# Moving the first layer's second half of modulations from the even mixer back to the setup

## The chip, the core and the metric

The program runs on one core of one Trainium2 chip. The metric is the device time of one execution in microseconds (us), the median of three runs.

## What is computed

A two-layer diffusion trunk runs over 128 context tokens and 512 latent tokens of width 1024, in fp32 throughout. Each layer takes six rows of modulation (shift, scale and gate, once for the mixer and once for the feed-forward part) from a conditioning vector, for two conditionings (context and latent):

```python
m = jax.nn.silu(cond) @ w_ada + b_ada            # (2, 1024) @ (1024, 6144), a matrix of its own per layer
sh1, sc1, g1, sh2, sc2, g2 = split(m, 6)
h = rms_norm(x, norm_mix) * (1 + sc1) + sh1;  x = x + g1 * mixer(h)
h = rms_norm(x, norm_ffn) * (1 + sc2) + sh2;  x = x + g2 * peer(h)
```

The mixer of layer 0 is windowed attention beside a state-space scan, that of layer 1 a gated recurrence. `peer` fetches, for every token, 128 experts' rows from two tables by index. Only the modulations bear on this change: each layer's `w_ada` is 25.2 MB.

## The kernel before

The five tiles of 128 tokens stay on the chip. The program is a row of stages, each a block in which the five engines have their own instruction lists; a block ends when all of them have ended, and the next starts then. The order around the change is `setup_phase` (L109), the norm and input projection of layer 0, `even_prepare` (L930: head norms, rotary turn, transposes, activations), `ssd_intra`, `ssd_scan` (L1158), `attention`, and then the output projection with `peer`.

**Setup.** SP issues `w_ada` tiles of 128 x 1536 (L125) and then 32 tiles of the router's weights (L129), all in order on one queue. The ring for `w_ada` has four slots (`WRING`), so load n waits until TensorE has used load n - 4. Eight loads make a group of 1536 columns, and `GROUPS = 2` of them give shift, scale and gate of layer 0's mixer. TensorE multiplies each tile with the two conditioning columns (L165), VectorE adds the bias and, for a scale, one and the norm's weight (L214, L217), and POOL's queue writes the rows to `mod_rows` in HBM (L151). The router's tiles are multiplied with the sub-keys (L175), copied out of PSUM by ScalarE (L191) and stored by ScalarE's queue (L195).

**Streamed groups.** The other 36 chunks of 256 columns are worked on during layer 0's mixer, in `LATER = 12` groups of 768 columns, eight loads of 384 KB each (L251), in a ring of six (`LRING`). `later_group` gives groups 0 to 3 to layer 0 and 4 to 11 to layer 1. Groups 0 to 4 (`IN_PREPARE`) run in `even_prepare` and 5 to 11 (`IN_SCAN`) in `ssd_scan`. TensorE's products (L262) stand between the mixer's own matmuls: in `even_prepare` the eight of a group follow the transposes (L1056, L1058) of a tile, in `ssd_scan` four follow each of the ten steps and 16 follow the last. ScalarE copies a finished group from PSUM (`later_keep`, L273) at places written out by hand: after each tile's copies and after the last Silu in `even_prepare`, and in `ssd_scan` five ahead of the output norm's statistics (L1248 to L1250) and two among them, at tiles 1 and 3. POOL adds bias and norm weight (L302, L306, L308), loads the next group's bias rows (L286, L290) and issues the stores to `mod_rows` (L316); its list ends by waiting for the stores of the last two groups.

Of the kernel before, what the change touches and what calls it, by code (L numbers as in the profile page):

```python
# [9 lines left out]
ALU = mybir.AluOpType  # L10
# [6 lines left out]
TILES = 5  # L17
# [75 lines left out]


WRING, FRING = 4, 4
GROUPS = 2
LATER = 12
IN_PREPARE, IN_SCAN = range(0, 5), range(5, LATER)
PIECE = 768
LRING = 6  # L100
UNITS = 16 * DEPTH
# [2 lines left out]
def setup_order():  # L104

    return [("w", n) for n in range(8 * GROUPS)] + [("f", f) for f in range(UNITS)]


def setup_phase(nc, m):  # L109


    s = m.sems
    seq = setup_order()
    with nc.Block() as block:
# [16 lines left out]
        @block.gpsimd  # L131
        def _(pool):
            for (dst, src) in m.const_loads:
                pool.dma_start(dst, src).then_inc(s.const.h, 16)
            for j in range(3):
                for r in range(2):
                    pool.dma_start(m.brow[32 * j + r:32 * j + r + 1, :, :],
                                   m.b_ada[0:1, :].rearrange("o (c j n) -> j o c n", j=3, n=512)[j][:, 0:GROUPS, :]).then_inc(s.const.h, 16)
            for c in range(GROUPS):
                p0 = 64 if c % 2 == 0 else 0  # L140
                pool.dma_start(m.nrow[p0:p0 + 2, c, :], m.norm_mix[0:1, c * 512:c * 512 + 512].to_broadcast([2, 512])).then_inc(s.const.h, 16)
            for l in range(DEPTH):
                pool.dma_start(m.keysT[:, l, :], m.p_keysT[l]).then_inc(s.keys.h, 16)
            pool.dma_start(m.x[:, 0, :], m.x_prompt[0]).then_inc(s.xld.h, 16)
            pool.dma_start(m.x[:, 1:, :], m.x_sample[0].rearrange("(t p) d -> p t d", p=P)).then_inc(s.xld.h, 16)
            for g in range(GROUPS):
                pool.wait_ge(s.mev.h, g + 1)
                for j in range(3):
                    n = 3 * (g % 4) + j
                    first = 12 * (g // 4) + (1, 0, 2, 4, 3, 5)[n // 2]  # L150
                    pool.dma_start(m.mod[first:first + 7:6, (n % 2) * 512:(n % 2) * 512 + 512], m.mrow[32 * j:32 * j + 2, g, :]).then_inc(s.modst.h, 16)  # L151
            pool.wait_ge(s.modst.h, 16 * 3 * GROUPS)
            pool.wait_ge(s.xld.h, 32)

        @block.tensor
        def _(pe):
            pe.wait_ge(s.cond.h, s.cond.at(48))
            nc.tensor.transpose(m.ps[7][:, 0:16], m.condr[:, :], m.ident[0:16, 0:16]).then_inc(s.condt.h, 1)
            pe.wait_ge(s.condr.h, s.condr.at(1))
            for kind, n in seq:  # L160
                if kind == "w":
                    g, k = n // 8, n % 8
                    pe.wait_ge(s.wq[n % WRING].h, 16 * (n // WRING + 1))
                    for j in range(3):
                        q = nc.tensor.matmul(m.ps[g][32 * j:32 * j + 2, :], m.condT[:, k, :], m.wa[:, n % WRING, j * 512:(j + 1) * 512],  # L165
                                             start=(k == 0), stop=(k == KC - 1))
                    q.then_inc(s.wk.h, 1)
                else:
                    pe.wait_ge(s.fq[n % FRING].h, 16 * (n // FRING + 1))
                    if n == 0:  # L170
                        pe.wait_ge(s.keys.h, 16 * DEPTH)
                    if n >= 3:
                        pe.wait_ge(s.fe.h, n - 2)
                    for k in range(KC):
                        q = nc.tensor.matmul(m.ps[2 + 2 * (n % 3) + k // 4][:, (k % 4) * P:(k % 4 + 1) * P], m.wqt[:, n % FRING, k * P:(k + 1) * P],  # L175
                                             m.keysT[:, n // 16, (n % 16) * P:(n % 16 + 1) * P], start=True, stop=True)
                    q.then_inc(s.fp.h, 1)
# [21 lines left out]
        @block.vector  # L199
        def _(dve):  # L200
            ch = Chain(dve, s.cv)
            dve.wait_ge(s.condt.h, s.condt.at(1))
            nc.vector.tensor_scalar(m.ce[:, :], m.ps[7][:, 0:16], -80.0, None, ALU.max).then_inc(s.condm.h, 1)
            dve.wait_ge(s.ce.h, s.ce.at(1))
            ch(nc.vector.tensor_scalar(m.ce[:, :], m.ce[:, :], 1.0, None, ALU.add))
            ch(nc.vector.reciprocal(m.ce[:, :], m.ce[:, :]))
            nc.vector.tensor_tensor(m.condT[:, :, :].rearrange("p k c -> p c k"), m.ce[:, :].rearrange("p (c k) -> p c k", c=2),
                                    m.ps[7][:, 0:16].rearrange("p (c k) -> p c k", c=2), ALU.mult).then_inc(s.condr.h, 1)
            dve.wait_ge(s.const.h, m.n_const)
            for g in range(GROUPS):  # L210
                dve.wait_ge(s.wk.h, 8 * (g + 1))
                for j in range(3):
                    v, n = m.mrow[32 * j:32 * j + 2, g, :], 3 * (g % 4) + j
                    q = nc.vector.tensor_tensor(v, m.ps[g][32 * j:32 * j + 2, :], m.brow[32 * j:32 * j + 2, g, :], ALU.add)  # L214
                    if n // 2 in (1, 4):
                        ch(q)
                        q = nc.vector.scalar_tensor_tensor(out=v, in0=v, scalar=1.0, in1=m.nrow[32 * j:32 * j + 2, g, :], op0=ALU.add, op1=ALU.mult)  # L217
                q.then_inc(s.mev.h, 1)
            ch.close()
# [2 lines left out]

def later_group(g):

    return (0, 12 + 3 * g) if g < 4 else (1, 3 * (g - 4))


def is_scale(chunk):
# [530 lines left out]
def off(t):  # L759

    return 0 if t == 0 else 132 + (t - 1) * P
# [168 lines left out]
def even_prepare(nc, m, out):  # L930

    s = Names()
    (s.ld, s.sq, s.rs, s.nrm, s.kvo, s.qt, s.qte, s.cmz, s.dts, s.dta, s.ca, s.cv, s.cp) = fresh(nc, m, "ld sq rs nrm kvo qt qte cmz dts dta ca cv cp", "er")
    bcast = lambda ap, n: ap.to_broadcast([P, n])
    with nc.Block() as block:
# [22 lines left out]
        def _(act):  # L958
# [25 lines left out]
            for c in range(XC):  # L984
                nc.scalar.activation(m.xc[:, c, :], m.xc[:, c, :], ACT.Silu, bias=m.cwb[:, c, CONV:CONV + 1]).then_inc(s.cmz.h, 1)
            nc.scalar.activation(m.z[:, :, :], m.z[:, :, :], ACT.Silu)
            later_keep(nc, m, act, IN_PREPARE[-1])
            act.wait_ge(s.cmz.h, XC)
            for g in range(2):
                nc.scalar.activation(m.cmz[g * 64:(g + 1) * 64, g, :], m.xc[g * 64:(g + 1) * 64, 5, :], ACT.Copy)  # L990
# [57 lines left out]
        @block.tensor  # L1048
        def _(pe):
            pe.wait_ge(s.ld.h, s.n_ld)  # L1050
            for t in range(TILES):
                pe.wait_ge(s.cp.h, t + 2)
                if t >= 2:
                    pe.wait_ge(s.qte.h, t - 1)
                for i in range(4):
                    nc.tensor.transpose(m.ps[t % 2][:, i * P:(i + 1) * P], m.qkv[:, t, i * P:(i + 1) * P], m.ident[:, :])  # L1056
                for i in range(2):
                    q = nc.tensor.transpose(m.ps[2 + t % 2][:, i * P:(i + 1) * P], m.kd[:, t % 2, i * P:(i + 1) * P], m.ident[:, :])  # L1058
                q.then_inc(s.qt.h, 1)
                if t < TILES - 1:  # L1060
                    for n in range(8 * t, 8 * t + 8):
                        later_product(nc, m, pe, n)
            for i in range(2):
                q = nc.tensor.transpose(m.ps[4][:, i * P:(i + 1) * P], m.kdc[:, i * P:(i + 1) * P], m.ident[:, :])
            q.then_inc(s.qt.h, 1)
            for n in range(8 * (TILES - 1), 8 * TILES):
                later_product(nc, m, pe, n)


def ssd_intra(nc, m):  # L1070
# [87 lines left out]
def ssd_scan(nc, m, out):  # L1158


    s = Names()
    (s.ld, s.so, s.xw, s.up, s.st, s.sto, s.ca, s.cv, s.sq, s.rs) = fresh(nc, m, "ld so xw up st sto ca cv sq rs", "ss")

    steps = [(0, 0), (0, 1)]
    for n in range(4):
        steps += [(1 + n, 0), (4 - n, 1)]
    with nc.Block() as block:
# [21 lines left out]
        @block.tensor  # L1189
        def _(pe):  # L1190
            for n, (t, d) in enumerate(steps):
                o = off(t)
                b = n % 2
                if n >= 2:
                    pe.wait_ge(s.st.h, n - 1)
                    if n == 2:
                        pe.wait_ge(s.ld.h, 80)
                    for g in range(2):
                        q = nc.tensor.matmul(m.ps[b][:, g * 256:(g + 1) * 256], m.cmz[:, g, o:o + P], m.st[:, d, :, :].rearrange("p h d -> p (h d)"), start=True, stop=True)
                    q.then_inc(s.sto.h, 1)  # L1200
                pe.wait_ge(s.xw.h, n + 1)
                nc.tensor.matmul(m.ps[2 + b][:, :], m.bmt[:, t, :], m.xw[:, b, :], start=True, stop=True).then_inc(s.up.h, 1)
                for i in range(4 * n, 4 * n + 4):
                    later_product(nc, m, pe, 8 * IN_SCAN[0] + i)
            for i in range(8 * IN_SCAN[0] + 4 * len(steps), 8 * LATER):
                later_product(nc, m, pe, i)

        @block.vector
        def _(dve):
# [31 lines left out]
        @block.scalar  # L1241
        def _(act):
            ch = Chain(act, s.ca)
            for g in IN_SCAN[:5]:
                later_keep(nc, m, act, g)
            for t in range(TILES):
                act.wait_ge(s.sq.h, t + 1)
                ch(nc.scalar.activation(m.pjunk[:, :], m.y[:, t, :], ACT.Square, accum_out=m.ss[:, t:t + 1]))  # L1248
                ch(nc.scalar.activation(m.ss[:, t:t + 1], m.ss[:, t:t + 1], ACT.Ln, scale=1.0 / DI, bias=m.eps[:, 0:1]))
                nc.scalar.activation(m.rs[:, t:t + 1], m.ss[:, t:t + 1], ACT.Exp, scale=-0.5).then_inc(s.rs.h, 1)  # L1250
                if t in (1, 3):
                    later_keep(nc, m, act, IN_SCAN[5 + t // 2])


def attention(nc, m):
# [735 lines left out]
```

## Time and profile before

| what | us |
|---|---|
| median of 3 runs (4863.12 to 4866.03) | 4863.67 |
| the profiled execution, whole | 4866.56 |
| its span, first to last instruction | 4864.8 |
| setup, start to the first load of the next stage | 137.69 |
| `even_prepare` | 317.8 to 394.6 |
| `ssd_intra` | 394.6 to 460.7 |
| `ssd_scan` | 460.7 to 548.8 |

Row lines of a timeline read: start, duration, engine, line, operation, written tile <- read tile, count of instructions merged, and in brackets the idle time before it with what ended it. PE is TensorE, DVE VectorE, ACT ScalarE; SPq, ACTq and POOL's DMA rows are issues of transfers, whose landing comes later. `work` is the arena in which most tiles lie.

### The profile page before, as it was taken

The page shows a single profiled execution, that of the slowest core. Times are in us where ns is not written, and L with a number is a line of the kernel's source. Part 1 is how long each engine was busy: PE and PEld are TensorE (multiplying, and loading weights), DVE is VectorE, ACT ScalarE, POOL GpSimd, SP SyncE. Part 2 cuts the span into 40 slices and gives each one's busy share as a digit, 9 for nine tenths or more (in the row PEclk, how much of TensorE's full clock was granted, in tenths as well). Part 3 has the DMA queues.
Part 4 walks back from the last instruction along what each step waited for, and adds up shares of the span by engine and source line. Part 5 has one row for each costly group of instructions (what it writes and reads, how often), then busy time and mean ns, then how long its engine had stood idle before and what let it go on. Part 6 is the DMA issues. An engine that isn't in the chain of part 4 may idle for free. (4 is left out here: it accounts for less than half of the span.)

```text
span 4864.8 us, 42103 instructions
## 1 busy us (share of the span) xinstructions
PE 3927.5 (81%) x12020; PEld 1822.3 (37%) x12020; DVE 3106.3 (64%) x8280; ACT 1063.9 (22%) x2840; POOL 2758.6 (57%) x2986
## 2 busy tenths in 40 slices
PE   6886797877877878877789997788878778778777
PEld 4445552322322323322356665433323223223222
DVE  0144767777777677776336666577777777776774
ACT  2112411111111111111245554111111111111111
POOL 0112327777677777777432232067777777776775
PEclk9887899999999999999899998899999999999999
DMA  9332449999999999999801101399999999999998
GB/s 383 116 118 99 166 179 405 386 409 407 387 409 404 389 405 397 400 408 409 303 23 49 48 25 38 120 365 394 403 404 392 409 404 387 409 403 388 409 409 344
DMA packets 462555, 1508.53 MB, mean 310 GB/s; under 512 B 52994, under 2 KB 102218, under 8 KB 459516
## 3 DMA queue, kind: packets, MB, share of 16 engines
q0 software_dynamic: 372832, 1347.38, 70.3%
q1 hardware_dynamic: 87196, 141.82, 8.5%
q10 hardware_dynamic: 2304, 16.78, 0.8%
q8 instruction: 88, 1.44, 0.1%
q14 instruction: 135, 1.11, 0.1%
HBM read 1484.84 MB, written 20.94 MB: 310 GB/s over the span
## 5 line engine op out<-in xcount | busy, mean ns | idle before, releaser
L720 PE MATMUL psall<-work 128*128 128x512 f32 x5120 | 2445.4, 609 | 653.6 <-DMA work<-in_p_v,idx 590.8
L528 DVE CUSTOM_DVE_ANT_0 work<-work,psall 128x1024 f32<-128x1024 f32 x1280 | 1518.3, 1218 | 853.8 <-DMA work<-in_p_u,idx 853.5
L720 PEld LDWEIGHTS psall<-work 128*128 128x128 f32 x5120 | 892.2, 190 | 2201.7 <-issue 1111.0
L441 POOL DMA_INDIRECT work<-in_p_u,idx x1280 | 1216.8, 951 | 745.3 <-issue 329.4
L449 POOL DMA_INDIRECT work<-in_p_v,idx x1280 | 1219.7, 953 | 493.0 <-issue 333.1
L629 ACT ACTIVATE work<-ident,work 128x128 f32<-128x128 f32 x1280 | 487.5, 399 | 1936.0 <-PE psall L720 1904.6
L1532 PE MATMUL psall<-work 128*128 128x512 f32 x640 | 284.3, 597 | 9.1 <-ACT work L1624 5.3
L667 PE MATMUL psall<-work 128*128 128x512 f32 x640 | 278.2, 592 | 0.0
L667 PEld LDWEIGHTS psall<-work 128*128 128x128 f32 x640 | 121.6, 190 | 153.1 <-issue 153.1
L1532 PEld LDWEIGHTS psall<-work 128*128 128x128 f32 x640 | 119.6, 192 | 145.7 <-issue 145.7
L1505 POOL TENSOR_SCALAR work<-work 128x256 f32<-128x256 f32 x40 | 33.8, 846 | 240.6 <-ACT work L1616 240.6
L619 ACT ACTIVATE work<-work 128x16 f32<-128x16 f32 x80 | 17.2, 216 | 634.8 <-DVE work L534 634.8
L1728 DVE TENSOR_TENSOR work<-psall,work 128x128 f32<-128x128 f32 x560 | 116.5, 285 | 54.8 <-ACT work L1643 54.8
L643 PE MATMUL psall<-work 128*128 128x512 f32 x320 | 141.1, 600 | 1.2 <-PEq L1456 1.2
L1514 POOL TENSOR_TENSOR work<-work 128x256 f32<-128x256 f32 x40 | 29.1, 728 | 155.3 <-ACT work L1622 155.3
L1696 DVE TENSOR_TENSOR work<-psall,ident 128x128 f32<-128x128 f32 x40 | 11.7, 292 | 164.2 <-PE psall L1585 164.2
L528 DVE DVE_READ_ACCUMULATOR2_ANT work<- 128x1 f32 x1280 | 105.2, 82 | 0.0
L1701 DVE COPY_PREDICATED work<-lmask,psall 128x128 f32<-128x128 uint8 x280 | 84.4, 301 | 30.3 <-DVE work L1701 2.3
L898 PE MATMUL psall<-work 128*128 128x512 f32 (+2 forms) x320 | 98.5, 468 | 0.0
L371 POOL TENSOR_TENSOR work<-work 128x1024 f32<-128x1024 f32 x10 | 28.9, 2916 | 115.0 <-DVE work L362 115.0
L592 ACT ACTIVATE work<-psall 128x512 f32<-128x512 f32 x40 | 23.6, 596 | 319.5 <-PE psall L667 319.5
L643 PEld LDWEIGHTS psall<-work 128*128 128x128 f32 x320 | 61.1, 193 | 76.6 <-issue 76.3
(283 smaller groups left out, 3796.5 us busy)
## 6 DMA issues: line engine op xcount, KB each, us to landing
work<-in_w_ada SPq DMA_DIRECT2D x96, 384.0 KB, 5.7
work<-in_p_u,idx POOLq DMA_INDIRECT x1280, 8.2
work<-in_p_v,idx POOLq DMA_INDIRECT x1280, 8.3
work<-in_o_w_in SPq DMA_DIRECT2D x40, 512.0 KB, 7.0
work<-in_p_w_qT SPq DMA_DIRECT2D x32, 512.0 KB, 8.1
wqk_rows<-work ACTq DMA_DIRECT2D x16, 1024.0 KB, 7.7
work<-in_w_ada SPq DMA_DIRECT2D x16, 768.0 KB, 9.9
work<-wqk_rows SPq DMA_DIRECT2D x2, 6144.0 KB, 19.4
```

The costliest lines, as they stand in the source:

```text
L441: nc.gpsimd.indirect_dma_start(m.ur[:, b, :], None, u_flat, bass.IndirectOffsetOnAxis(ap=e, axis=0)).then_inc(s.ud[b].h, 16)
L449: nc.gpsimd.indirect_dma_start(m.vr[:, b, :], None, v_flat, bass.IndirectOffsetOnAxis(ap=e, axis=0)).then_inc(s.vd[b].h, 16)
L528: nc.vector.tensor_tensor_reduce(m.ur[:, b, :], m.ur[:, b, :], m.h2p[:, :], 1.0, 0.0, ALU.mult, ALU.add, m.d16[:, j:j + 1]).then_inc(s.ufr ...
L629: nc.scalar.activation(m.dgb[:, j % DIAGS, :], m.ident[:, :], ACT.Copy, scale=m.wt[:, t % 2, i * TOPK + j:i * TOPK + j + 1]).then_inc(s.dg ...
L643: q = nc.tensor.matmul(ps[bank(t) + b][:, :], m.mixT[:, t, k, :], m.ew[:, b, k, :], start=(k == 0), stop=(k == KC - 1))
L667: q = nc.tensor.matmul(ps[(2 if t == 0 else 6) + n % 2][:, :], m.phT[:, k, :], w[:, :, k * P:(k + 1) * P], start=(k == 0), stop=(k == KC - 1))
L720: q = nc.tensor.matmul(o[:, k * 512:(k + 1) * 512], m.dgb[:, j % DIAGS, :], m.vr[:, b, k * 512:(k + 1) * 512], start=(i == 0 and j == 0), ...
L898: q = nc.tensor.matmul(m.ps[n % 8][:, 0:width], m.hT[:, k, c * P:(c + 1) * P], m.ew[:, p % 2, k, 0:width], start=(k == 0), stop=(k == KC - 1))
L1505: nc.gpsimd.tensor_scalar(m.alf[:, b, t, :], m.raw[:, x, 256:512], 0.0, None, ALU.min)
L1532: nc.tensor.matmul(ps[0][:, :], m.hT[:, k, t * P:(t + 1) * P], m.ow[:, b, k, 0:4, :].rearrange("p g n -> p (g n)"), start=(k == 0), stop=( ...
L1701: q = nc.vector.copy_predicated(m.So[:, t, :], m.lmask[:, l, :], ps[5 + r // 4][:, (r % 4) * P:(r % 4 + 1) * P])
L1728: q = nc.vector.tensor_tensor(out_v, in_v, ref, ALU.subtract)
```

## The change

The setup does four groups in place of two, and with them all of layer 0; the streamed groups are layer 1's eight, four in each stage. The setup's PSUM banks are used in turn, so the first product of a third or fourth group waits until VectorE has read the bank. The hand-placed work of the groups that are gone leaves `even_prepare` and `ssd_scan`.

```diff
-GROUPS = 2
-LATER = 12
-IN_PREPARE, IN_SCAN = range(0, 5), range(5, LATER)
+GROUPS = 4
+LATER = 8
+IN_PREPARE, IN_SCAN = range(0, 4), range(4, LATER)
...
-                pool.dma_start(m.nrow[p0:p0 + 2, c, :], m.norm_mix[0:1, c * 512:c * 512 + 512].to_broadcast([2, 512])).then_inc(s.const.h, 16)
+                pool.dma_start(m.nrow[p0:p0 + 2, c, :], (m.norm_mix, m.norm_ffn)[c // 2][0:1, c % 2 * 512:c % 2 * 512 + 512].to_broadcast([2, 512])).then_inc(s.const.h, 16)
...
                     pe.wait_ge(s.wq[n % WRING].h, 16 * (n // WRING + 1))
+                    if k == 0 and g >= 2:
+                        pe.wait_ge(s.mev.h, g - 1)
...
-                        q = nc.tensor.matmul(m.ps[g][32 * j:32 * j + 2, :], ...
+                        q = nc.tensor.matmul(m.ps[g % 2][32 * j:32 * j + 2, :], ...
...
-    return (0, 12 + 3 * g) if g < 4 else (1, 3 * (g - 4))
+    return 1, 3 * g
...
             nc.scalar.activation(m.z[:, :, :], m.z[:, :, :], ACT.Silu)
-            later_keep(nc, m, act, IN_PREPARE[-1])
...
-                if t < TILES - 1:
+                if t in IN_PREPARE:
                     for n in range(8 * t, 8 * t + 8):
                         later_product(nc, m, pe, n)
...
-            for n in range(8 * (TILES - 1), 8 * TILES):
-                later_product(nc, m, pe, n)
...
-                for i in range(4 * n, 4 * n + 4):
+                for i in range(4 * n, min(4 * n + 4, 8 * len(IN_SCAN))):
                     later_product(nc, m, pe, 8 * IN_SCAN[0] + i)
-            for i in range(8 * IN_SCAN[0] + 4 * len(steps), 8 * LATER):
-                later_product(nc, m, pe, i)
...
-            for g in IN_SCAN[:5]:
+            for g in IN_SCAN:
                 later_keep(nc, m, act, g)
...
-                if t in (1, 3):
-                    later_keep(nc, m, act, IN_SCAN[5 + t // 2])
```

VectorE's addition (L214) reads the bank `g % 2` in the same way.

## Rows read from the trace of the kernel before

**Rows 1.** The page, 40 equal slices of 121.6 us: GB/s moved by DMA.

```profile
GB/s 383 116 118 99 166 179 405 386 409 407 387 409 404 389 405 397 400 408 409 303 23 49 48 25 38 120 365 394 403 404 392 409 404 387 409 403 388 409 409 344
```

**Rows 2.** Windows: stretch, length, busy us (instructions) by engine, clock, DMA share, GB/s.

```profile
0.00:137.40 137.40, 90.26 (x609) 62.15 (x609) 6.24 (x12) 35.07 (x66) 11.39 (x25) 0.98 0.95 372
30.00:36.00 6.00, 3.76 (x12) 0.20 (x12) 2.73 (x4) 0.00 (x0) 0.56 (x2) 1.00 1.02 416
45.00:49.00 4.00, 2.29 (x15) 0.24 (x18) 0.00 (x0) 0.00 (x0) 0.00 (x0) 1.00 0.96 382
```

**Rows 3.** Timeline of the setup: TensorE's products, VectorE's eviction, and the setup's end.

```profile
36.90 1.88 PE L165 MATMUL psall<-work,condT 128*2 128x512 f32 x6 [1.44 <-DMA work<-in_w_ada]
43.05 1.03 PE L165 MATMUL psall<-work,condT 128*2 128x512 f32 x6 [0.67 <-DMA work<-in_w_ada]
48.72 1.03 PE L165 MATMUL psall<-work,condT 128*2 128x512 f32 x6 [0.86 <-DMA work<-in_w_ada]
51.29 1.39 DVE L214 TENSOR_TENSOR work<-psall,work 2x512 f32<-2x512 f32 x2
133.34 0.33 ACTq L195 DMA_DIRECT2D wqk_rows<-work  x1
137.69 1.27 SPq L333 DMA_DIRECT2D work<-mod_rows  x3
```

**Rows 4.** Timeline of the preparation's end: ScalarE, POOL, and the next stage's first matmul.

```profile
367.33 1.62 POOL L286 DMA_DIRECT2D work<-in_b_ada  x3 [0.29 <-POOL work L308]
374.54 1.15 ACT L273 ACTIVATE work<-psall 2x256 f32<-2x256 f32 x3 [0.22 <-DMA mod_rows<-work]
380.86 1.56 POOL L316 DMA_DIRECT2D mod_rows<-work  x3 [0.29 <-POOL work L302]
384.86 1.13 ACT L273 ACTIVATE work<-psall 2x256 f32<-2x256 f32 x3
387.51 1.28 ACT L991 ACT_TABLE_LOAD   x1
388.72 1.56 POOL L316 DMA_DIRECT2D mod_rows<-work  x3 [0.29 <-POOL work L302]
394.70 1.09 PE L1085 MATMUL psall<-ident,work 128*128 128x128 f32 x4 [14.90 <-PEq L935]
```

**Rows 5.** Timeline at a stage's end without POOL: last copy, next stage's first issue.

```profile
460.00 0.69 DVE L1129 COPY work<-psall 128x512 f32<-128x512 f32 x1 [7.18 <-PE psall L1110]
460.96 1.42 SPq L1172 DMA_DIRECT2D work<-in_state_ssd  x2
```

**Rows 6.** Timeline of the scan's last steps and end: VectorE, ScalarE, POOL, TensorE.

```profile
512.06 1.56 POOL L286 DMA_DIRECT2D work<-in_b_ada  x3 [0.29 <-POOL work L302]
514.29 0.69 DVE L1220 TENSOR_TENSOR work<-psall,work 128x512 f32<-128x512 f32 x1 [0.90 <-PE psall L1199]
517.82 0.69 DVE L1234 TENSOR_TENSOR work<-work 128x512 f32<-128x512 f32 x1
518.61 0.69 DVE L1235 TENSOR_TENSOR work<-work 128x512 f32<-128x512 f32 x1
518.72 2.29 POOL L302 TENSOR_TENSOR work<-work 2x256 f32<-2x256 f32 x2 [3.57 <-ACT work L273]
519.41 1.02 DVE L1236 TENSOR_TENSOR work<-work 128x512 f32<-128x512 f32 x1
532.60 3.79 DVE L1239 SCALAR_TENSOR_TENSOR work<-work,rs 128x512 f32<-128x512 f32 x4
537.45 1.15 ACT L273 ACTIVATE work<-psall 2x256 f32<-2x256 f32 x3 [6.51 <-PE psall L262]
540.05 0.75 DVE L1239 SCALAR_TENSOR_TENSOR work<-work,rs 128x512 f32<-128x512 f32 x1 [3.66 <-ACT rs L1250]
541.67 1.56 POOL L316 DMA_DIRECT2D mod_rows<-work  x3 [0.29 <-POOL work L302]
548.92 0.98 PE L1291 MATMUL psall<-work 128*128 128x128 f32 x3 [11.53 <-PEq L1167]
```

More of the change, by code:

```diff
@@ L163, in _ @@
                     pe.wait_ge(s.wq[n % WRING].h, 16 * (n // WRING + 1))
+                    if k == 0 and g >= 2:
+                        pe.wait_ge(s.mev.h, g - 1)
                     for j in range(3):
-                        q = nc.tensor.matmul(m.ps[g][32 * j:32 * j + 2, :], m.condT[:, k, :], m.wa[:, n % WRING, j * 512:(j + 1) * 512],
+                        q = nc.tensor.matmul(m.ps[g % 2][32 * j:32 * j + 2, :], m.condT[:, k, :], m.wa[:, n % WRING, j * 512:(j + 1) * 512],
                                              start=(k == 0), stop=(k == KC - 1))
@@ L213, in _ @@
                     v, n = m.mrow[32 * j:32 * j + 2, g, :], 3 * (g % 4) + j
-                    q = nc.vector.tensor_tensor(v, m.ps[g][32 * j:32 * j + 2, :], m.brow[32 * j:32 * j + 2, g, :], ALU.add)
+                    q = nc.vector.tensor_tensor(v, m.ps[g % 2][32 * j:32 * j + 2, :], m.brow[32 * j:32 * j + 2, g, :], ALU.add)
                     if n // 2 in (1, 4):
```

## The prediction, made before the changed kernel was run

> **What bounds the kernel now.** The first view is the page's row of slices: most of the span moves 365 to 409 GB/s, and only slices 2 to 6 and 21 to 26, the two mixers, stay far below [rows 1]. The change touches the first slice, the setup, and slices 3 to 5, where the mixer of layer 0 receives the streamed groups. The second view is the windows. The setup lives by its transfers: its DMA share is 0.95 over 137.4 us, and 1.02 at 416 GB/s in one stretch of it [rows 2]. More bytes there are more time. The third view is the timeline at the ends of the two mixer stages, since a stage lasts as long as its last engine. In the preparation that is POOL: ScalarE copies group 4 out of PSUM at 384.86, after its Silus, POOL adds the bias and issues the stores from 388.72 to 390.28, and the next stage's first matmul comes 4.4 us behind, at 394.70 [rows 4]. In the scan, VectorE's last line is over at 540.80, POOL issues its last stores from 541.67 to 543.23, and the next stage starts at 548.92, 5.7 us behind [rows 6]. So what the change saves is read from those two tails, and what it costs from the setup's pace.
>
> 0.2% of the time is 9.7 us; a measurement of this kernel can hardly tell less from no change.
>
> **Setup: cost.** Added are 16 loads of 768 KB (16 x 786432 = 12.58 MB), with 96 matmuls on TensorE, eight instructions on VectorE, and on POOL's queue two norm rows and six stores. Three loads in a row landed at the pace of TensorE's starts, 43.05 to 48.72, which is 5.67 / 3 = 1.89 us or 416 GB/s [rows 3]. I take this price, because these are the same loads from the same ring after the other queues' loads have gone: 16 x 1.89 = **+30.2 us**. At the windows' rates the same bytes cost 32.9 us (382, the window around those loads, share 0.96) and 33.8 us (372, the setup's mean) [rows 2]. So the bounds are 30.2 and 33.8.
>
> The rest adds nothing. A tile's six matmuls take 1.03 us on TensorE, under the 1.89 us between loads; earlier they took 1.88 us, with 1.44 us of waiting ahead of them [rows 3]. If it fell back to that pace it would just keep up. The new wait stands ahead of group 2's first product, and behind it on TensorE stand all further products and the router's matmuls. It asks for VectorE's reading of group 0, over long before. For group 3 it asks for group 1, whose reading ended at 52.68 [rows 3], while group 3's first product comes at about 48.72 + 9 x 1.89 = 65.7. VectorE and POOL idle in the setup (6 and 11 busy us of 137) [rows 2], and the last rows go out some 50 us before the setup's end, which ScalarE's last router store sets [rows 3]. SP's 16 issues are in order ahead of the router's loads; that delay is the 30.2 us itself.
>
> **Preparation: gain.** Group 4 goes: eight loads, 48 matmuls, one `later_keep`, its bias and store issues. The four groups before it keep their places, and the two stages' groups bring scale rows in the same number. So nothing ahead of ScalarE's keep at 374.54 moves. Then ScalarE's list is the longest. It ended at 388.79 (table load, 387.51 + 1.28); without the keep of 1.13 us, and without the 0.22 us that the keep before it waited for a store that now goes out 1.62 us earlier (POOL no longer loads group 4's bias at 367.33 ahead of it), it ends at 387.44 [rows 4]. A stage that ends with a compute engine hands over in 0.27 us: 460.69 to 460.96 [rows 5]. The next stage starts at 387.71 instead of 394.70: **-7.0 us**. Next late is POOL: its last stores are those issued until 382.42, now until 380.80, and with the longer tail of 5.7 us it is done at 386.5. Without the 1.62 us it would be 388.1 and the gain 6.6; if the keep's place on ScalarE gives nothing back it is 5.9.
>
> **Scan: gain.** Seven groups become four, so 24 loads and 144 matmuls go, and steps 8 and 9 have no products. Term by term, from the timeline [rows 6]. VectorE's wait of 0.90 us for L1199 in the last step goes, since no product stands ahead of that matmul: 0.9. The five rounds of L1234 to L1236 took 517.82 to 532.60, 14.8 us. Until POOL began its next additions at 518.72, one operation followed another after 0.79 to 0.80 us and took 0.69; the L1236 that followed, with POOL adding, took 1.02. POOL now has nothing left there, because the fourth group's stores take the place of the bias issues at 512.06, so five rounds are 5 x (0.79 + 0.80 + 0.69) = 11.4: 3.4. The five L1239 ended at 540.80, 8.2 us after 532.60, since ScalarE stood in a keep until 538.60 before the last tile's statistics; at 0.75 each they are 3.75: 4.45. A tile's statistics take about 1.45 us (the last keep ended at 538.60, L1239 was released at 540.05), so they are done before VectorE has worked off its first four. POOL's tail from 540.80 to 548.92 goes but for 0.27: 7.85. Sum **-16.6 us**: attention begins at 532.3. POOL, next late, would be done by 513.6 + 5.7 = 519.3, TensorE before. If the slow VectorE operations are not POOL's doing, the 3.4 falls away and the L1239 stay at 3.79 / 4 = 0.95 each (3.45 gained instead of 4.45): 12.2. So the bounds are 12.2 and 16.6.
>
> **Sum.** 30.2 - 7.0 - 16.6 = **+6.6 us**. The profiled execution took 4866.56, 1.76 beside its span and 2.9 above the median; with the sum it would be 4873.2. On the median of 4863.67 it is **4870.3 us**, 0.14% more. With every bound at its bad end it is 33.8 - 5.9 - 12.2 = +15.7. Nothing later hangs on it: the rows that the feed-forward part of layer 0 needs are written earlier, those of layer 1 still long before use.
>
> **Rivals.** First, slower: the four-slot ring does not keep the transfers dense when nothing else is queued. At first POOL's loads of the tokens and keys filled gaps, and around the last loads the router's tiles did, yet the share there was 0.96 at 382 GB/s [rows 2]. The place is the 16 new loads, the price 33.8 us at the setup's mean, the time 4863.67 + 33.8 - 23.6 = 4873.9; it decides from 33.3 us, or 2.08 us a load. Against it speak the measured 1.89 us. The Trainium skill (DMA: Bandwidth & Descriptors, Specifications) gives a limit of about 358 GB/s for what one core draws from HBM; by that alone, as an estimate, the loads cost 35.1 us and the sum is +11.5 us, 4875.2. The 416 GB/s window speaks against that limit here [rows 2], and so does the same page's section Bandwidth, which has 425 GB/s for one core alone.
>
> Second, slower too: the scan's tail stays, because another last wait takes POOL's place. Then 7.85 us are missing and the time is 4878.1. The lists of the other engines, gone through above, leave none that late.
>
> Third, less: the setup has room. At 416 instead of 372 GB/s its 137.4 us would hold 14.5 us more of transfers; if the loads filled all of it they cost 15.7 us, and the time is 4863.67 + 15.7 - 23.6 = 4855.8, 0.16% less. Against it: the missing part lies at the start, before the first load lands, and in the last 4 us, where the last store lands [rows 3]; a load in the middle fills neither.
>
> **How the numbers follow.** The forecast gets 0.70, the first rival 0.20, the second 0.05, the third 0.05. The first two give slower, 0.25. The third gives 0.02 for faster, as it would need 2 us more, and 0.03 for the same, which with the forecast is 0.73. The range runs from 4865, some 5 us under the forecast (the runs before spread over 2.9 us, and the terms are each good to about 1 us), to 4878, which takes in the first rival and nearly the second; left out are the third and the worst sums.
>
> **What would show it.** Right: L165 goes on at 1.89 us up to about 79 us; the next stage's first load is at 168; the preparation ends with ScalarE's table load and is 7 us shorter; in the scan L1234 to L1236 take 0.7 each, VectorE is last, and the stage is 16 to 17 us shorter. Wrong: gaps over 1 us before L165's products, a stage that still ends with 4 to 6 us behind POOL's last store, or L1236 still over 1 us. The forecast falls if the setup grows by over 33 us or by under 15.

## The result, and the profile after

The changed kernel takes **4874.50 us**, the median of 20 runs, beside 4865.13 for the kernel before in its 20: a ratio of 1.0020, with an interval of 1.0014 to 1.0026. So it is 9.4 us slower (6.8 to 12.7), about the 0.2% that the prediction took for the least that can be told from no change; with 20 runs of each kernel the interval is 0.06% to either side, so the loss is clear of the noise. A second session gave 4874.02 against 4867.41 (below): +6.6 us. The profiled execution spans 4876.3 us, 11.5 more than that of before.

Where those 11.5 us lie, by the first instruction of each stage in the two timelines:

| stage | before | after | difference |
|---|---|---|---|
| setup, to the first load of `mod_rows` | 137.69 | 170.71 | +33.0 |
| norm and input projection | 180.37 | 180.65 | +0.3 |
| `even_prepare` | 76.64 | 67.85 | -8.8 |
| `ssd_intra`, which the change does not touch | 66.26 | 71.83 | +5.6 |
| `ssd_scan` | 87.94 | 71.11 | -16.8 |
| `attention` | 78.97 | 79.36 | +0.4 |
| the rest | 4236.93 | 4234.79 | -2.1 |

The page's slices after, beside [rows 1]: where slices 3 to 5 moved 118, 99 and 166 GB/s, they now move 56, 85 and 145, since the preparation begins 33 us later and fewer groups are streamed.

```profile
GB/s 374 219 56 85 145 151 393 390 407 406 389 409 405 392 406 397 404 406 409 318 25 48 46 26 38 114 365 391 399 403 388 409 402 390 410 403 393 409 408 346
```

**The setup.** Windows of the changed kernel, the columns as in [rows 2]: the whole setup, then two places of the added loads and an undisturbed one.

```profile
0.00:170.40 170.40, 111.25 (x705) 64.64 (x705) 11.70 (x20) 35.38 (x66) 15.37 (x33) 0.87 0.96 374
58.00:60.00 2.00, 1.98 (x12) 0.10 (x6) 0.00 (x0) 0.00 (x0) 0.00 (x0) 0.50 1.05 389
60.00:62.00 2.00, 1.52 (x9) 0.10 (x6) 0.00 (x0) 0.00 (x0) 0.00 (x0) 0.98 0.92 305
62.00:64.00 2.00, 1.03 (x6) 0.10 (x6) 0.00 (x0) 0.00 (x0) 0.00 (x0) 1.00 0.84 277
76.00:78.00 2.00, 1.03 (x6) 0.10 (x6) 0.00 (x0) 0.00 (x0) 0.00 (x0) 1.00 1.04 424
```

The mean rate of 374 GB/s is that of before (372): the stage is longer by its bytes. But the added loads don't run evenly. TensorE's products of the 16th load and of the last, one in the middle, and the setup's end, in the timeline (the answer to [rows 3]):

```profile
49.78 3.69 PE L167 MATMUL psall<-work,condT 128*2 128x512 f32 x12 [1.08 <-DMA work<-in_w_ada]
57.00 3.49 PE L167 MATMUL psall<-work,condT 128*2 128x512 f32 x12 [2.16 <-DMA work<-in_w_ada]
81.90 1.03 PE L167 MATMUL psall<-work,condT 128*2 128x512 f32 x6 [0.85 <-DMA work<-in_w_ada]
166.35 0.33 ACTq L197 DMA_DIRECT2D wqk_rows<-work  x1
170.71 1.75 SPq L335 DMA_DIRECT2D work<-mod_rows  x4
```

From 49.78 to 81.90 lie 16 loads: 32.12 / 16 = 2.01 us each, not 1.89. After 49.78 and after 57.00, 12 matmuls take 3.69 and 3.49 us instead of 2.06: TensorE is at its lower clock of 1.2 GHz (granted 0.50 in the window from 58). Behind the second of these the transfer rate falls to 305 and 277 GB/s. Ahead of the product at 57.00 TensorE waited 2.16 us for its load, where 0.85 goes with an even pace.

The clock column of [rows 2] can't be used for this: it has 1.00 from 30 to 36, where a tile took 1.88 us. In a second profile of the same kernel (the kernel before again, below) a tile takes the same 1.88 us, with a granted clock of 0.50.

**The preparation's end**, ScalarE, POOL and the next stage's first matmul, against [rows 4]:

```profile
405.85 1.13 ACT L275 ACTIVATE work<-psall 2x256 f32<-2x256 f32 x3
412.48 1.56 POOL L318 DMA_DIRECT2D mod_rows<-work  x3 [0.29 <-POOL work L304]
417.63 1.28 ACT L992 ACT_TABLE_LOAD   x1
419.21 1.08 PE L1084 MATMUL psall<-ident,work 128*128 128x128 f32 x4 [14.66 <-PEq L937]
```

ScalarE's table load ends at 418.91 and the next stage starts 0.30 behind it. POOL has issued its last store at 414.04, 5.2 us before the end, where its tail was 4.4. All four profiles with the new preparation end so, 0.29 to 0.30 us behind the table load, with POOL's last issue 5.1 to 7.1 us back.

**The scan's end**, POOL, VectorE and the next stage's first issue, against [rows 6]:

```profile
541.76 1.56 POOL L318 DMA_DIRECT2D mod_rows<-work  x3 [0.29 <-POOL work L304]
543.99 0.69 DVE L1217 TENSOR_TENSOR work<-psall,work 128x512 f32<-128x512 f32 x1
547.51 0.69 DVE L1231 TENSOR_TENSOR work<-work 128x512 f32<-128x512 f32 x1
549.11 0.69 DVE L1233 TENSOR_TENSOR work<-work 128x512 f32<-128x512 f32 x1
558.50 3.40 DVE L1236 SCALAR_TENSOR_TENSOR work<-work,rs 128x512 f32<-128x512 f32 x5
562.15 1.00 SPq L1365 DMA_DIRECT2D work<-in_e_w_out  x2
```

L1217 has no wait in front of it, where its counterpart had 0.90 us; the five rounds take 547.51 to 558.50 and the five L1236 follow at once; VectorE ends at 561.90, and the stage 0.25 behind it.

### The profile page after: what moved, and what is told of

Same layout as the page of the kernel before. It is cut to its first block and busy times, and to the rows that moved or that the text cites. A ratio compares the mean times of both kernels' runs of the same rounds, so it can differ in the third digit from the quotient of the medians.

```text
span 4876.3 us, 41843 instructions
## 1 busy us (share of the span) xinstructions
PE 3925.9 (81%) x11924; PEld 1821.6 (37%) x11924; DVE 3110.0 (64%) x8288; ACT 1059.4 (22%) x2828; POOL 2729.7 (56%) x2946
## 5 line engine op out<-in xcount | busy, mean ns | idle before, releaser
L669 PEld LDWEIGHTS psall<-work 128*128 128x128 f32 x640 | 121.6, 190 | 153.1 <-issue 153.1
L1500 POOL TENSOR_SCALAR work<-work 128x256 f32<-128x256 f32 x40 | 33.8, 844 | 234.1 <-ACT work L1611 234.1
L594 ACT ACTIVATE work<-psall 128x512 f32<-128x512 f32 x40 | 23.6, 596 | 319.3 <-PE psall L669 319.3
```

The costliest lines, as they stand in the source:

```text
L669: q = nc.tensor.matmul(ps[(2 if t == 0 else 6) + n % 2][:, :], m.phT[:, k, :], w[:, :, k * P:(k + 1) * P], start=(k == 0), stop=(k == KC - 1))
L1500: nc.gpsimd.tensor_scalar(m.alf[:, b, t, :], m.raw[:, x, 256:512], 0.0, None, ALU.min)
```

## The experiments

The ratios are against runs of the kernel before on the same chip. Three questions: what each half of the change is worth by itself, whether the ring sets the pace of the added loads, and whether the time that the streams cost in the mixer can be had without the change.

**The changed kernel again**, unedited.

> The changed kernel as it is, for a second profile. By the profile after, its stages against the kernel before are: setup +33.0 us, preparation -8.8, ssd_intra +5.6, scan -16.8. Theory: the setup, preparation and scan differences belong to the change and come again within 1 us each. The 5.6 us of ssd_intra, in which the trace shows a lower granted TensorE clock and no other matmul, either belong to the change too (then ssd_intra is 71 to 73 us again) or to this one execution (then it lies anywhere between 66 and 72). Time against before: +7 to +11 us.

4874.02 against 4867.41 us, ratio 1.0015 (1.0006 to 1.0025): +6.6 us. Its `ssd_intra` took 66.94 us with a granted clock of 0.83, where the first profile of the changed kernel had 71.83 and 0.76. So that stage's 5.6 us in the table above belong to the execution and not to the change. The setup (170.43) and the scan (72.24) came again to about 1 us; the preparation took 69.90, 2.1 us more than in the first profile, and there the expectation missed.

**The kernel before again**, unedited.

> The kernel before as it is, for a second profile. Two profiles of the same setup work (changed kernel and the setup-only one) ended it at 170.7 and 168.5 us, and two of the small setup at 137.7 and 140.7. Theory: the setup's end moves by 2 to 3 us from execution to execution, and so do the preparation (by 2) and ssd_intra (66 to 72, with the granted clock); then this setup ends between 137 and 141, and the forecast's 30.2 us is a fair mean. Rival: the profile of before was typical and the added loads cost 33; then it ends at 137.7 within 0.5. Time: the same as before.

1.0003 (0.9994 to 1.0013): the same kernel in two places of one session differs by 3.3 us in the median, 4870.27 against 4866.93. The setup ends at 136.41, earlier than either side of the expectation had it. This execution of the old kernel has the long `ssd_intra`. Windows of exactly that stage, in this run:

```profile
393.74:465.23 71.49, 61.96 (x425) 61.36 (x425) 49.60 (x180) 15.43 (x30) 0.00 (x0) 0.76 0.00 1
```

and in the profile of before:

```profile
394.70:460.96 66.26, 56.62 (x425) 55.92 (x425) 49.22 (x180) 15.43 (x30) 0.00 (x0) 0.83 0.00 1
```

The same 425 matmuls are busy 5.3 us longer at the lower granted clock, and the stage is 5.2 us longer.

**The setup alone**: the kernel before with the changed setup, and all twelve streamed groups left in place.

```diff
-GROUPS = 2
+GROUPS = 4
```

(with the edits at L141, L163, L165 and L214 from the change)

> The kernel before, with the changed kernel's setup alone: the 16 loads, products, evictions and stores of two more groups, while all twelve streamed groups stay. Theory: the setup ends 33 us later (170.7) and nothing else moves, so the time is before +33 us (+31 to +35). Rival: some of the 33 us is given back later, because the streams then read what is already there or the later stages shift against each other; then under +30.

4898.14 us, ratio 1.0062 (1.0045 to 1.0079): **+30.7 us** (22 to 38), just under the 31 to 35 expected. The setup ends at 168.52; the preparation takes 79.25 and the scan 87.08, beside 76.64 to 78.11 and 87.30 to 88.07 in the other profiles of the old form, so neither gives anything back to speak of.

**The streams alone**: the changed kernel, whose setup loads only two groups. It leaves out the products of the other two, but still evicts and stores four groups' rows.

```diff
-                for n, (l, c, k) in [... for n in range(8 * GROUPS)]
+                for n, (l, c, k) in [... for n in range(8 * LOADED)]   # LOADED = 2
...
-                dve.wait_ge(s.wk.h, 8 * (g + 1))
+                dve.wait_ge(s.wk.h, 8 * min(g + 1, LOADED))
...
```

> The changed kernel without the 16 added loads and their 96 matmuls: the rows of layer 0's feed-forward part are evicted from the products of the mixer's groups, so they hold the mixer's columns instead of their own. Theory: preparation and scan are shorter as in the changed kernel (8.8 and 16.8 us), the setup ends at 137.7 to 139, and the time is before -24 to -26 us if ssd_intra stays at 66 us. Rival: with the streams ended earlier, ssd_intra runs at the lower clock and gives 5 to 6 us back; then -18 to -20.

4842.79 us, ratio 0.9946 (0.9930 to 0.9963): **-24.6 us** (18 to 34). The preparation and the scan take 71.56 and 71.03. The setup ends at 140.72, later than expected; the six profiles of the old setup end it at 133.52 to 138.94. Whether the evictions and stores that it kept cost this, or the execution, was not separated. The two halves add up to 30.7 - 24.6 = +6.1, close to the +6.6 of the same session: nothing shows that one half needs the other.

**A ring of eight slots in the setup** of the changed kernel.

```diff
-                    if n >= WRING:
-                        sp.wait_ge(s.wk.h, n - WRING + 1)
-                    sp.dma_start(m.wa[:, n % WRING, :], ...).then_inc(s.wq[n % WRING].h, 16)
+                    if n >= SRING:                       # SRING = 8
+                        sp.wait_ge(s.wk.h, n - SRING + 1)
+                    sp.dma_start(m.wa[:, n % SRING, :], ...).then_inc(ring[n % SRING].h, 16)   # ring: eight semaphores
...
```

> The changed kernel with eight slots in place of four for the setup's loads. Theory (my first rival): with four slots the queue runs thin between landing and reissue, 2.06 us a load in place of 1.89; with eight the setup ends 2 to 3 us earlier, at 167.7 to 168.7 us, and no gap between the loads' products is over 1 us once POOL's loads are over. Rival: the transfers themselves, or TensorE's clock, set 2.06 us; then the setup still ends at 170 to 171. Time: 2 to 3 us under the changed kernel, or the same.

1.0013 (1.0004 to 1.0023), the same as the changed kernel's 1.0015; the setup ends at 170.81. Still, the ring shows in the rows. Windows with eight slots, a stretch at the lower clock, the one behind it, and the one where four slots had dipped:

```profile
40.00:44.00 4.00, 3.44 (x12) 0.20 (x12) 0.00 (x0) 0.00 (x0) 0.00 (x0) 0.50 1.02 415
44.00:48.00 4.00, 2.39 (x15) 0.20 (x12) 0.00 (x0) 0.00 (x0) 0.00 (x0) 0.96 1.02 416
60.00:64.00 4.00, 2.32 (x18) 0.20 (x12) 0.00 (x0) 0.00 (x0) 0.00 (x0) 1.00 1.02 416
```

Its products in the timeline, 18 loads apart:

```profile
46.24 1.03 PE L168 MATMUL psall<-work,condT 128*2 128x512 f32 x6 [0.87 <-DMA work<-in_w_ada]
...
80.78 1.03 PE L168 MATMUL psall<-work,condT 128*2 128x512 f32 x6 [0.86 <-DMA work<-in_w_ada]
```

(80.78 - 46.24) / 18 = 1.92 us a load: with eight slots the rate stays at 415 to 416 GB/s behind a slow stretch. With four slots the last 16 loads took 2.01 us each in the first profile, and 2.05 in the two others of this setup (48.94 to 81.69 in the changed kernel again, 49.51 to 82.28 in the setup alone). So the eight slots give 1.4 to 2.0 us over 16 loads, and this execution has it no longer at the setup's end. From the last product to the end of the setup it took 90.0 us, and 88.8 in the changed kernel; over the ten profiles without this edit that part lies anywhere from 85.7 to 91.3. So the ring's share of the pace is seen in the loads of one profile against three; that it is worth anything in the time was not shown.

**Pacing the streams** in the kernel before: five products behind each of the scan's steps in place of four, so that none are left for the end, and the ScalarE copies moved forward with them.

```diff
-                for i in range(4 * n, 4 * n + 4):
+                for i in range(5 * n, 5 * n + 5):
...
-            for g in IN_SCAN[:5]:
+            for g in IN_SCAN[:6]:
...
-                if t in (1, 3):
-                    later_keep(nc, m, act, IN_SCAN[5 + t // 2])
+                if t == 2:
+                    later_keep(nc, m, act, IN_SCAN[6])
```

> The kernel before with the same twelve streamed groups, but five products behind each scan step in place of four, six instead of 16 behind the last, and ScalarE's copies of groups 10 and 11 ahead of the statistics and behind tile 2's. Theory: the scan's tail of 16.6 us is not the price of 24 loads, but of their late place, of POOL's work behind it and of ScalarE waiting in its list; the loads need about 1 us each, so all 56 are in by 57 us of the scan, and the stage shrinks from 88 to 78 to 82 us. Time: before -6 to -10 us. Rival: POOL (60 busy us of 88) is the bound, and the earlier products only make the mixer's steps wait; then the scan stays at 86 to 90 us.

4868.13 against 4866.93 us, 1.0003 (0.9994 to 1.0012), and the scan takes 88.07 us: the rival's time, and the theory fails. Timeline of its end: two of the last products, VectorE's additions beside POOL's, ScalarE's last copy, POOL's stores, the next stage.

```profile
527.10 0.61 PE L262 MATMUL psall<-work,condT 128*2 128x256 f32 x6 [1.11 <-DMA work<-in_w_ada]
531.85 0.61 PE L262 MATMUL psall<-work,condT 128*2 128x256 f32 x6 [1.10 <-DMA work<-in_w_ada]
533.69 0.68 DVE L1234 TENSOR_TENSOR work<-work 128x512 f32<-128x512 f32 x1
535.23 1.15 ACT L273 ACTIVATE work<-psall 2x256 f32<-2x256 f32 x3
536.53 2.98 POOL L302 TENSOR_TENSOR work<-work 2x256 f32<-2x256 f32 x3 [1.41 <-ACT work L273]
536.67 1.12 DVE L1235 TENSOR_TENSOR work<-work 128x512 f32<-128x512 f32 x1
539.80 1.56 POOL L316 DMA_DIRECT2D mod_rows<-work  x3 [0.29 <-POOL work L302]
547.03 1.62 PE L1291 MATMUL psall<-work 128*128 128x128 f32 x6 [14.58 <-PEq L1167]
```

The products wait for their loads to the last, and the stage still starts 5.7 us behind POOL's last issue (541.36).

**Pacing, and a shorter list on POOL**: the same, with the 1 of a scale row added by ScalarE as it copies, and the preparation's last copy ahead of the last Silus.

```diff
-        q = nc.scalar.activation(m.lrow[...], m.ps[...], ACT.Copy)
+        q = nc.scalar.activation(m.lrow[...], m.ps[...], ACT.Copy, bias=1.0 if is_scale(later_group(g)[1] + j) else 0.0)
...
-                nc.gpsimd.tensor_scalar(v, v, 1.0, None, ALU.add).then_inc(s.hr.h, 1)
...
+                if c == 2:
+                    later_keep(nc, m, act, IN_PREPARE[-1])
             nc.scalar.activation(m.z[:, :, :], m.z[:, :, :], ACT.Silu)
-            later_keep(nc, m, act, IN_PREPARE[-1])
```

> As the run with five products a step, and besides ScalarE adds the one of the scale rows while it copies them (twelve POOL operations of 0.85 to 1.1 us fewer), and in the preparation it copies group 4 behind the third Silu instead of behind the last. Theory: POOL's list shortens by 1.8 us for a group with two scale rows, the scan ends with VectorE at 76 to 79 us, and the preparation at 72 to 74 instead of 76.6; time before -12 to -16 us, under both kernels. Rival: POOL's tail behind its last store stays the end of both stages, and it is before -6 to -10.

4865.24 against 4866.93 us, 0.9994 (0.9985 to 1.0003): no change that can be told from none, and less than either side of the expectation. The preparation falls to 72.56 us as expected, from 76.6 to 79.3 in four runs with the old one; the scan stays at 87.88. In the preparation POOL's last issue ends at 387.82 and the next stage's first matmul is at 392.24: once more 4.42 us behind.

**SP issues the last stores**: in the kernel before, each stage's last three stores go out on SP's queue, which then waits for them in POOL's place.

```diff
+        if g == groups[-1]:
+            continue
         for j in range(3):
             ...
             pool.dma_start(m.mod[...], m.lrow[...]).then_inc(later_stored(m, g), 16)
...
+def later_last(m, sp, g):
+    sp.wait_ge(s.hr.h, s.hr.base)
+    ...
+        sp.dma_start(m.mod[...], m.lrow[...]).then_inc(s.outd.h, 16)
+    ...
+    sp.wait_ge(s.outd.h, s.outd.base)
```

> The kernel before, but SP issues the last group's three stores to the modulation rows in the preparation and in the scan, where POOL did. Theory: a good part of the 4.4 and 5.7 us between POOL's last store issue and the next stage is the way that POOL's own queue ends, and not the landing, which the trace gives as 1.5 to 1.6 us; then the time from POOL's last addition to the next stage's first instruction falls from 6.3 and 7.5 us to 3 to 4, the preparation is 2 to 3 and the scan 3 to 4 us shorter, and the time is before -4 to -7 us. Rival: the store's landing in HBM sets the tail whoever issues it; then it stays at 6 to 7.5 us and the time is the same.

4859.76 against 4867.71 us, **0.9984 (0.9975 to 0.9993)**: 8.0 us faster (3.4 to 12.2). Timeline of both ends, POOL's last additions, SP's stores, the next stage:

```profile
385.64 2.29 POOL L302 TENSOR_TENSOR work<-work 2x256 f32<-2x256 f32 x3 [4.29 <-ACT work L273]
388.02 0.85 SPq L331 DMA_DIRECT2D mod_rows<-work  x3
391.00 1.09 PE L1102 MATMUL psall<-ident,work 128*128 128x128 f32 x4 [11.84 <-PEq L951]
...
534.92 2.82 POOL L302 TENSOR_TENSOR work<-work 2x256 f32<-2x256 f32 x3
537.81 0.85 SPq L331 DMA_DIRECT2D mod_rows<-work  x3
542.05 1.04 SPq L1388 DMA_DIRECT2D work<-in_e_w_out  x2
```

From POOL's last addition to the next stage it is now 3.07 and 4.31 us; before it was 6.27 (388.43 to 394.70, by [rows 4]) and 7.54 (541.38 to 548.92, by [rows 6]). That is 3.2 us in each stage, 6.4 in all, so the theory holds for the tails; the 1.6 us by which the time fell further lie within its interval.

**All of these together** on the kernel before: pacing, the shorter list, SP's last stores, and the scan's first six streamed loads issued by SP during `ssd_intra`.

```diff
+        @block.sync                        # in ssd_intra
+        def _(sp):
+            for n in range(8 * IN_SCAN[0], 8 * IN_SCAN[0] + LRING):
+                later_load(m, sp, n)
```

> The kernel before with all that the runs so far point to and no more loads in the setup: five products a scan step, the one of the scale rows added by ScalarE, group 4 copied behind the third Silu, the scan's first six loads issued by SP during ssd_intra (whose DMA share is 0), and the last stores issued by SP. Theory: the scan's 56 loads come about 1.1 us apart, from a ring that SP fills behind TensorE's products; six of them early bring the last product from 532 to 525, and the tail is 3 us shorter: scan 76 to 80 us, preparation 69 to 73; time before -10 to -16 us, under both kernels. Rival: the mixer's steps and POOL's list take up what the loads give; scan 82 to 86 and before -4 to -8.

4854.49 against 4867.71 us, **0.9975 (0.9966 to 0.9985)**: 13.2 us faster than the kernel before (7.3 to 16.5), the best of all that still do the whole work. Timeline of both ends:

```profile
383.70 0.85 SPq L329 DMA_DIRECT2D mod_rows<-work  x3
387.07 1.28 ACT L985 ACT_TABLE_LOAD   x1
388.65 1.09 PE L1106 MATMUL psall<-ident,work 128*128 128x128 f32 x4 [10.08 <-PEq L949]
...
534.43 3.86 DVE L1261 SCALAR_TENSOR_TENSOR work<-work,rs 128x512 f32<-128x512 f32 x5
535.17 0.85 SPq L329 DMA_DIRECT2D mod_rows<-work  x3
539.40 1.04 SPq L1392 DMA_DIRECT2D work<-in_e_w_out  x2
```

The preparation now ends with ScalarE's table load, as in the changed kernel. The scan ends 3.4 us behind SP's last issue (536.02), and its 84.32 us are those of the run with SP's stores alone (84.49): the six early loads and the pacing bought nothing that can be seen there. So the time fell as the theory said, but the scan is where the rival had it (82 to 86). The two stages account for 7.2 of the 13.3 us by which this profile is shorter than that of before (73.09 in place of 76.64, and 84.32 in place of 87.94); the rest lies in stages that these edits leave alone, and what is behind it was not found.

## Why the prediction was right, and where it was off

The forecast was a small loss that a measurement can hardly tell from no change, +6.6 us and 4870.3; it came out at +9.4 in one session and +6.6 in the other. The size is about right, and both gains came about as the prediction says; the cost was put too low. The 4.2 us between 4874.50 and the forecast are 1.5 of a higher median of the kernel before (4865.13 in place of 4863.67) and 2.8 of the sum. Its terms, in us; the fourth column takes the mean of all profiles with the old and with the new form of a stage (the setup of the streams alone counted as old, that with eight slots as new), since one stage differs by 5 us and more between executions of the same code:

| term | forecast | the two profiles | mean over profiles (old, new) | timed alone |
|---|---|---|---|---|
| setup | +30.2 | +33.0 | +33.1 (7, 4) | +30.7 |
| preparation | -7.0 | -8.8 | -8.1 (4, 4) | |
| scan | -16.6 | -16.8 | -15.9 (3, 4) | |
| the two together | -23.6 | -25.6 | -24.0 | -24.6 |
| sum | +6.6 | +7.4 | +9.1 | +6.1 |

**Setup: the mechanism right, the size too small.** It lives by its transfers, and bytes put into it come out as time; that was shown by the run with the setup alone, which costs all of its loads and gives nothing back elsewhere. The step that was off is the price of 1.89 us a load, taken from three loads in a row, and in it the sentence on TensorE's slow pace, that it "would just keep up". It doesn't: a tile takes 1.88 us at 1.2 GHz against 1.89 between loads, and with four slots some of these stretches, though not each, are followed by slower transfers (277 and 305 GB/s above); with eight slots the stretch shown above was not. Taken row by row the loads came at 2.01 to 2.05 us, 32.1 to 32.8 in all.

Two of the prediction's own signs of being wrong stand here: waits of over 1 us ahead of the products (1.08 at 49.78, 2.16 at 57.00), and a setup that grew by 33.0 us, just on the mark of 33 from which the forecast was to fall. That the total came out near the forecast even so is in part luck: in the two profiles the gains are 2.0 us larger than forecast and pay for most of the 2.8 that the setup is dearer. The range, too, took in the first rival beside the forecast.

**Preparation: right.** Its end passed to ScalarE's table load, with a hand-over of 0.30 (0.27 forecast), and POOL was done before it.

**Scan: right by each term.** The wait of 0.90 us went; the five rounds lost 14.8 - 11.0 = 3.8 us (3.4 forecast); the L1236 take 3.40 in place of 8.2 (4.8, 4.45 forecast); the end is 0.25 behind VectorE, where it was 8.12 (7.87, 7.85 forecast). The slow VectorE operations of before go with POOL's additions, as the prediction had it: with POOL done, L1231 to L1233 take 0.69 each. In the paced kernel, where POOL is still at work, the same three lines (there L1234 to L1236) take 0.68 between two of POOL's additions (533.69) and up to 1.15 beside one (1.12 at 536.67).

**The rivals.** The first, a ring that is not dense, is right in its mechanism and a little too dear in its price: it asked for 33.8 us and decided from 2.08 us a load; the loads took 2.01 to 2.05, and the means of the setup (33.1 / 16 = 2.07) come near that point. The total can't tell it from the forecast: its +10.2 us is nearer to the +9.4 of the first session, the forecast's +6.6 to the second. The figure that went with it, the Trainium skill's limit of about 358 GB/s for one core's HBM (DMA: Bandwidth & Descriptors, Specifications), does not hold here: the added loads ran at 12.58 MB / 32.12 us = 392 GB/s, and with eight slots the windows show 415 to 416. The second, a scan whose tail stays, falls with the 0.25 us. The third, a setup with room, falls with the 33 us. That nothing later hangs on the change holds: `attention` and the rest moved by +0.4 and -2.1.

What the sum had in it without naming it: the 24 us that the change gained in the mixer are not all the price of streaming. About 6 to 8 us were the two ends behind POOL's stores, and the run with all edits keeps twelve streamed groups and is 13.2 us faster than before. No run got the rest without taking groups out: with all edits the scan still takes 84.32 us, against 71.0 to 72.2 with three groups fewer. The change paid for these gains with 33 us of transfers in a stage whose DMA was already busy (share 0.95).

## What to carry to other kernels

Before transfers are taken out of a stage that has DMA to spare and put into one that is bound by it, look at which instruction ends the first stage: here a part of its loss lay in who issues the last stores, and changing that alone gained 8.0 us where moving the work lost 6.6 to 9.4. A small transfer at a block's end costs its whole way to completion (4.4 and 5.7 us from POOL's queue, 2.1 and 3.4 from SP's), so issue it early or on the queue that answers sooner. A ring that gives 1.89 us a load for three loads in a row need not do so for sixteen, with TensorE at both of its clocks: price the loads over a longer stretch.

## What the runs showed of the hardware that was not expected

- Three small stores with which POOL ends its list hold the stage for 4.42 us (preparation) and 5.69 us (scan) behind their last issue; the same stores issued by SP for 2.13 (388.87 to 391.00) and 3.39 us (538.66 to 542.05), and their issue takes 0.85 instead of 1.56 us. The landing of POOL's stores is 1.5 to 1.6 us of it by the trace of before. Why the two queues differ was not tried.
- The same 425 matmuls of `ssd_intra` ran at a granted clock of 0.83 in some executions and 0.76 in others, of either kernel (0.79 and 0.80 occur too), and the stage took 66.3 to 71.8 us by it. These 5.6 us are nearly as much as the whole effect of the change, so two profiles alone can't carry a difference of this size.
